# A table copy between two DRAM tensors: its last 14 pieces issued behind other weight chunks

## The edit

Where the last 14 pieces of the copy are issued.

Two pieces are issued behind each of chunks 20 to 26: the four of the memory's values and the first three of its queries. The four pieces behind the experts' query weights and the ten turns are gone; the last gain row (`FINROW`) is still loaded at the same event as before.

```diff
-            if c < W_SLOTS or 17 <= c < C_MO or c >= C_OUT2:
+            if c < W_SLOTS or 17 <= c < 20 or c == C_MO - 1 or c >= C_OUT2:
                 return 0
             return 4 if 8 <= c < 17 else 1 if C_FF1 <= c < C_IN2 else 2
 
-        LATE_PIECES, LATE_TURNS = 4, 10
-        assert sum(map(pieces_after, range(C_END))) + LATE_PIECES + LATE_TURNS == len(pieces)
+        assert sum(map(pieces_after, range(C_END))) == len(pieces)
...
             sp.wait_ge(go_ready, NB)
             for i in range(2, 4):
                 sp.dma_start(wq[:, i, :], A["w_pq"][i]).then_inc(wq_landed[i], 16)
-            for piece in pieces[done:done + LATE_PIECES]:
-                copy_piece(*piece)
-            done += LATE_PIECES
-            for turn in range(LATE_TURNS):
-                sp.wait_ge(u_free[2], turn + 1)
-                if turn + 1 == EARLY // RING:
-                    sp.dma_start(FINROW[:], A["gain_rows"][3].partition_broadcast(P)).then_inc(row3_landed, 16)
-                copy_piece(*pieces[done])
-                done += 1
             assert done == len(pieces)
+            sp.wait_ge(u_free[2], EARLY // RING)
+            sp.dma_start(FINROW[:], A["gain_rows"][3].partition_broadcast(P)).then_inc(row3_landed, 16)
```

## The program it belongs to

```python
def memory_cross_attention(h, mem_n, w_mq, w_mk, w_mv, w_mo):
    q = (h @ w_mq).reshape(B, S, MEM_HEADS, MEM_HEAD_DIM)
    k = (mem_n @ w_mk).reshape(B, M, MEM_HEADS, MEM_HEAD_DIM)
    v = (mem_n @ w_mv).reshape(B, M, MEM_HEADS, MEM_HEAD_DIM)
    ...
    return o @ w_mo

def peer_ffn(h, wq, subkeys, u, v):
    ...
    def block(args):                       # 128 tokens
        xb, eb, gb = args
        ub = jnp.take(u, eb, axis=0)
        hid = jax.nn.gelu(jnp.einsum('tkd,td->tk', ub, xb), approximate=False) * gb
        vb = jnp.take(v, eb, axis=0)
        return jnp.einsum('tk,tkd->td', hid, vb)
```

## Baseline

| what | before |
|---|---|
| time, median of 3 runs | 2510.67 us (2509.71 to 2513.3) |
| span of the profiled execution | 2512.2 us |
| TensorE busy (matmul) | 2218.4 us, 88% |
| VectorE busy | 1389.2 us, 55% |
| ScalarE busy | 778.7 us, 31% |
| GpSimd busy | 818.9 us, 33% |
| DMA moved | 799.67 MB, mean 318 GB/s |
| queue of the gathers, share of 16 engines | 52.3% |
| queue of SyncE's transfers, share of 16 engines | 31.0% |
| first pieces issued, last piece issued | 31.4 us, 1302.7 us |
| the 14 pieces of the change issued | 4 at 1116.1 to 1118.2 us, 10 at 1161.3 to 1302.7 us |
| chunks of the memory's values issued | 4 at 346.1 to 366.8 us |
| chunks of the memory's queries issued | 4 at 373.7 to 403.1 us |

### Its profile

How to read it: one execution, slowest core, us unless ns; L and a number is a source line. 1 busy time by engine, 2 the same in 40 slices (tenths; PEclk the granted TensorE clock), 3 DMA queues, 4 the chain that set the end, 5 groups by cost and what they waited for, 6 DMA issues and landing times.

```text
span 2512.2 us, 24199 instructions
## 1 busy us (share of the span) xinstructions
PE 2218.4 (88%) x8267; PEld 1370.6 (55%) x8270; DVE 1389.2 (55%) x3168; ACT 778.7 (31%) x2086; POOL 818.9 (33%) x743
## 2 busy tenths in 40 slices
PE   9999999999999999999978799998777777777776
PEld 6777788778888877775642243443333333333222
DVE  2423312367576444648987644434777657776544
ACT  3233432342011143742211132332333332333322
POOL 5211114130000123314557654553333333434332
PEclk9997999999999999899989999999999999999999
DMA  6985545357877567548999999999999999999997
GB/s 202 313 273 165 169 164 174 94 208 292 292 287 276 184 212 274 168 163 283 361 389 409 412 418 417 417 417 419 401 406 417 416 422 420 406 417 422 421 422 309
DMA packets 154552, 799.67 MB, mean 318 GB/s; under 512 B 15536, under 2 KB 16064, under 8 KB 98880
## 3 DMA queue, kind: packets, MB, share of 16 engines
q0 software_dynamic: 92160, 536.91, 52.3%
q1 hardware_dynamic: 62272, 261.22, 31.0%
HBM read 795.98 MB, written 136.31 MB: 371 GB/s over the span
## 4 chain that ended last, share of the span: by engine, by line
PE 50%; DMA 30%; DVE 9%; POOL 4%; ACT 3%; issue 3%; SPq 0%; DVEq 0%; POOLq 0%; ACTq 0%
DMA weights<-side_by_side,scratch 15%; PE bank L1615 12%; DMA area<-in_peer_v,scratch 9%; PE bank L1189 9%; PE bank L1191 9%; PE bank L1190 9%; DVE weights L2112 3%; PE bank L1301 3%; DMA weights<-in_peer_u,scratch 3%; DMA area<-side_by_side,scratch 2%; PE bank L1236 1%; POOL weights L633 1%; DMA weights<-in_w_in 1%; POOL area L642 1%; PE bank L1281 1%
## 5 line engine op out<-in xcount | busy, mean ns | idle before, releaser
L1615 PE MATMUL bank<-area,gain_row 128*128 128x512 f32 x1088 | 521.0, 617 | 142.7 <-ACT gain_row L1041 106.1
L2112 DVE CUSTOM_DVE_ANT_0 weights<-weights,bank 128x1024 f32<-128x1024 f32 x360 | 433.8, 1219 | 312.4 <-DMA weights<-side_by_side,scratch 266.8
L1615 PE MATMUL bank<-weights,gain_row 128*128 128x512 f32 x960 | 458.6, 621 | 96.2 <-ACT gain_row L1041 96.2
L1615 PEld LDWEIGHTS bank<-area,gain_row 128*128 128x128 f32 x1088 | 199.7, 194 | 448.0 <-issue 235.5
L1615 PEld LDWEIGHTS bank<-weights,gain_row 128*128 128x128 f32 x960 | 185.9, 199 | 359.0 <-issue 211.5
L660 POOL DMA_INDIRECT weights<-side_by_side,scratch x240 | 229.3, 955 | 336.0 <-PE bank L1615 324.0
L557 POOL CAST weights_split<-weights 128x2048 fp32r<-128x2048 f32 x25 | 47.4, 1897 | 819.5 <-DMA weights<-in_w_in 486.8
L2112 DVE CUSTOM_DVE_ANT_0 area<-area,bank 128x1024 f32<-128x1024 f32 x144 | 175.0, 1220 | 164.6 <-DMA area<-side_by_side,scratch 164.2
L1041 ACT ACTIVATE gain_row<-ident,scratch 128x128 f32<-128x128 f32 x512 | 187.7, 397 | 248.6 <-PE bank L1615 237.3
L660 POOL DMA_INDIRECT area<-side_by_side,scratch x144 | 144.1, 1000 | 261.3 <-PE bank L1615 244.9
L1048 ACT ACTIVATE scratch<-scratch 128x2 f32<-128x2 f32 x192 | 39.0, 203 | 570.0 <-DVE scratch L2112 569.9
(11 more groups left out here) (315 smaller groups left out, 3257.1 us busy)
## 6 DMA issues: line engine op xcount, KB each, us to landing
side_by_side<-in_peer_u SPq DMA_DIRECT2D x64, 1024.0 KB, 10.8
side_by_side<-in_peer_v SPq DMA_DIRECT2D x64, 1024.0 KB, 13.1
weights<-in_w_ff SPq DMA_DIRECT2D x32, 1024.0 KB, 6.0
scratch<-in_w_ada SPq DMA_DIRECT2D x48, 512.0 KB, 6.6
weights<-in_w_in SPq DMA_DIRECT2D x22, 1024.0 KB, 8.4
area<-in_w_pq SPq DMA_DIRECT2D x4, 2048.0 KB, 8.8
weights<-in_w_mk SPq DMA_DIRECT2D x4, 1024.0 KB, 6.5
weights<-in_w_out SPq DMA_DIRECT2D x4, 1024.0 KB, 17.3
```

The lines of the kernel that those rows point to most:

```text
L1615: ins = pe.matmul(acc[b][:, cols], wdiag[:, n % 4, :], row[:, cols], start=(r == 0), stop=(r == SLOTS - 1))
L2112: dve.tensor_tensor_reduce(out=row, in0=row, in1=token[b][:], scale=1.0, scalar=0.0, op0=ALU.mult, op1=ALU.add, accum_out=hid[:, r:r + 1]) ...
```

## A guess before measuring

The prediction took the DMA engines to bound the kernel from about 1320 us on, so earlier gains are kept. 14 us won at the first block's rows less 4 at the queries gave 10 us less: 2500 us, range 2491 to 2509.

## Measured

Run time went down by 0.73%.

The changed kernel takes 2490.71 us (median of 4 runs, 2489.36 to 2491.3), the kernel before beside it 2510.19 us: a ratio of 0.9927, 95% interval 0.9899 to 0.9954. By the medians that is 19.5 us less. Two later comparisons of the same two kernels give 0.9949 (0.9925 to 0.9973) and 0.9931 (0.9907 to 0.9956), or 16.6 and 15.8 us by their medians.

A forecast was written before the change was run, and what follows sets the result against it.

The forecast's parts named there:

- The bound after 1320 us: From about 1320 us to the end: DMA engines bound the kernel at busy share 1.02 to 1.03, 417 GB/s; earlier gains kept.
- What the ten pieces give back, 14 us: First block's rows, 1160 to 1325 us: removing ten pieces wins 14 us; VectorE waited 18.7 us, TensorE idled 16.6.
- The ten pieces' 31 us of DMA time: First block's rows: ten pieces take some 31 us of transfer out of the stretch; not all comes back.
- the forecast's estimate was 3.1: 1250 to 1275 us: each copy piece holds the DMA engines for 3.1 us, estimated with other traffic at 417 GB/s.
- The queue ahead of the query weights, 4 us: Values' and queries' chunks: pieces queue ahead, first query chunk lands near 390.5 instead of 378.7, costing 4 us.
- The forecast's own two starts: First query chunk: after 6.4 us of splitting, TensorE starts it at 397 instead of 391.9 us.
- The way to a slower kernel, 2522 us: All seven chunks of values and queries held up 3 us each, VectorE returning only 10 us; chance of slower 0.09.

## Afterwards

### Why the direction was right and the time too high

**Main cause.** Ten 1 MB copies no longer run beside the first block's row gathers. Between the same two VectorE instructions (at 1126 and 1326 us before) the kernel took 200.5 and 201.1 us in two traces before, and 182.3, 182.3 and 181.9 us in three after. Of the 18.2 us between the first two traces, 15.1 are VectorE's waits for gathered rows (18.7 us before, 3.6 after), 2.1 are busy time (178.1 to 176.0 us), and the rest are small gaps. A gather of 128 rows of `u` took 11.7 us from issue to landing with the copies beside it and 6.4 us without (medians). The kernel has eight slots for these rows, and back to back VectorE starts a dot product every 1.14 us; as an estimate from these numbers, a slot is wanted again some 9 us after it was freed, so 11.7 us is too late and 6.4 us is not. All that follows, 1186 us, kept its length within 0.6 us, so the gain reached the end whole. That the ten turns did it, and not the four pieces issued from 1116 us, is shown by moving those four alone: 2505.51 against 2506.58 us, and the stretch still 202.4 us. Nor was it the end of the copy, for which the second block's gathers wait: before, the last piece had landed at 1311.7 us, and the first gather from `side_by_side` is issued at 1414.87 us.

**The bound after 1320 us: right, as far as the runs show.** The forecast had the DMA engines bound the rest of the kernel, so that what is won ahead of it is kept. DMA moved 417 GB/s at 1450 us before and 416 after; over the whole rest it stood at a share of 1.00 and 410 GB/s in all eight traces, and the length stayed.

**What the ten pieces give back, 14 us: too small, 18.6 measured (the means of two traces before and three after).** The forecast set VectorE's wait for rows, 18.7 us, beside TensorE's idle time of 16.6 us ahead of the first weighted row, took the second for a further limit, and counted 14, below both, without a step that gives the difference. TensorE's idle time was no limit: it still waited 6.2 us there after the change. The limit was VectorE itself, busy 97.94 of the 100 us from 1200 to 1300 us. The right estimate was nearly the whole wait; why the busy time shrank by 2.1 us as well isn't shown. The ten pieces' 31 us of DMA time could not come back in full, as the forecast said: the DMA share has fallen to 0.86 to 0.89 in three stretches of 25 us between 1200 and 1300.

**Where the two queues meet.** From 1200 to 1310 us before, the gathers' queue took 77.9% of the DMA engines' time and SyncE's queue with the pieces 22.1%:

```profile
q0 software_dynamic: 9071, 33.04, 77.9%
q1 hardware_dynamic: 1975, 7.59, 22.1%
```

The 22.1% are 24 us for 7.59 MB, or 3.4 us for each 1 MB piece; the forecast's estimate was 3.1. While a piece moved, the two queues shared more evenly: from 1254.0 to 1259.7 us the gathers had 311 packets and 52.4%, the piece 269 and 50.0%; from 1268.2 to 1274.6 us it was 405 and 59.8% against 268 and 42.8%. The Trainium skill ("DMA: Bandwidth & Descriptors", section "Queues, rings and completion order") says that a DMA engine goes round the queues it has work for, a packet at a time. The shares while a piece moved agree roughly with a division of that kind; the runs here don't show the size of a turn.

**The queue ahead of the query weights, 4 us: too small, 8 measured.** The mechanism was right: the pieces ahead of the first query chunk made it late. The forecast had it land 11.8 us later; its wait from issue to split grew by 12.8 us (5.0 to 17.9). The Trainium skill ("DMA: Bandwidth & Descriptors", section "Queues, rings and completion order") has the descriptors of one queue taken up in ring order on each engine; the grown wait agrees. Set against the start of the same stage, which the trace after reaches 7.8 us sooner, the split began 13.0 us later (378.73 before, 383.89 after). Before, it was done 6.7 us ahead of TensorE's start with it (385.22 and 391.92), so TensorE started 6.3 us later. The forecast's own two starts, 391.9 and 397 us, are 5 us apart, and it counted 4 without a reason. What it had no term for is the clock: behind the idle time TensorE's granted clock stood at one half (1.2 instead of 2.4 GHz) for 3.4 us from 391.0 us, some 1.7 us of work lost; the kernel before has no such drop between 304 and 477 us. 6.3 and 1.7 make the 8. Nor did it have the fourth chunk of values late, for which TensorE waited 2.1 us; that is part of the 6.3. The stage with these chunks took 116.1 and 116.4 us before and 124.1, 124.5 and 124.0 after. With the same 14 pieces in a time when the DMA engines idle (behind chunks 27 and 30) it took 116.8 us, and the kernel 2483.68 us, 7.3 us less than the changed one. With 14 further copies at the early place and the late ones kept it took 125.9 us.

**The way to a slower kernel, 2522 us: no.** For that, every one of the seven chunks of values and queries with pieces behind it would have held TensorE up by 3 us, and VectorE returned only 10 us. In the first trace after, two chunks held it up, by 2.1 and 3.6 us, and VectorE returned 18 us.

**The sum.** The forecast was 14 - 4 = 10 us less, 2500 us, and 18.6 - 8 is 10.6: two errors, of 4.6 and 4 us, cancel, which is luck. The medians of three comparisons show 15.8 to 19.5 us. The rest is not in what the change moved, and its cause stays open. The best candidate is the stage from 200 to 282 us, ahead of the first moved piece. Its length goes with TensorE's granted clock: 66.6 us in the two traces with a clock of 1.00 from 200 to 250 us, 69.7 in the three with 0.93, and 71.3, 73.6 and 82.1 with 0.90, 0.83 and 0.62. The four traces of kernels with the ten late pieces have a mean of 74.2 us and the four of kernels without them 68.2, which would be the missing 5 to 6 us. But the instructions up to there are the same, two traces of the kernel before differ by 11 us there, and the runs of one kernel scatter over up to 25 us. The mean granted clock of all runs doesn't settle it either: it was 0.9692 in 39 runs before and 0.9725 in 15 after, and the first block's rows alone, with 24 us at half clock in both traces before and 7 us in all three after, account for 0.0034.

### What to carry to other kernels

When bulk transfers run beside a stage that waits for its own gathers, look at the wait of the engine that consumes the gathers. Here 15.1 of its 18.7 us of waits went and the stretch became 18.2 us shorter, until that engine was busy 98% of the time; another engine's idle time of 16.6 us was no cap. A bulk transfer ahead of weights costs what the delay of the next chunk on the same queue exceeds that chunk's slack: here 13.0 us of delay less 6.7 us of slack, and some 1.7 us at half clock behind the idle time. So it belongs behind the last chunk before a stretch without loads: the same 14 pieces cost 8 us behind seven chunks, most of them issued 7 us apart, and some 3 us where the DMA engines had idled. Before a difference of 10 us is explained, set the same instruction's start side by side in several traces of the same kernel: the stages that vary by themselves show up at once.

### What was not expected of the hardware

One program's time varies more than its first four runs tell: the kernel before ran between 2508.84 and 2513.3 us in the first four runs, and between 2495.46 and 2520.68 us in 25 later ones. Its two traces are 8.5 us apart in span (2512.2 and 2503.7 us), and the stage from 200 to 282 us alone differs by 10.8 us, with a granted clock of 0.62 in one trace and 0.90 in the other from 200 to 250 us. A short wait can also cost more than itself: in all three traces after, TensorE had two waits at the values' and queries' chunks, one of 1.9 to 2.1 us and one of 3.4 to 3.7 us, and right behind the longer one 3.4 us at half clock.
